# Final RMSNorm of a decoder trunk: row transposes moved in among the last products, token sums of two tiles on TensorE

**Profile.** The page is one execution under the profiler, slowest core; times in us unless marked ns, Lnnn a source line. Parts: engine busy times, 40 slices in busy tenths (PEclk is TensorE's granted clock), DMA queues, the critical chain, the costliest instruction groups (busy, mean ns, idle before and its releaser), DMA issues.

```text
span 2677.8 us, 40182 instructions
## 1 busy us (share of the span) xinstructions
PE 2571.4 (96%) x16087; PEld 2512.0 (94%) x16087; DVE 1195.8 (45%) x1999; ACT 622.2 (23%) x1280; POOL 622.3 (23%) x317
## 2 busy tenths in 40 slices
PE   7889999999998999999799999999999999999997
PEld 6889999999998899998799999999999999999997
DVE  5867566656753344344412315543132142234434
ACT  5735545445552211111000000110010010010112
POOL 2421121212111111120322323432121112213421
PEclk9999999999999999999899999999999999999998
DMA  4212122212201342551613112111111111111211
GB/s 154 81 51 65 44 66 67 65 34 74 63 19 42 108 55 78 99 88 36 116 45 106 55 39 106 47 41 47 48 40 48 48 40 48 40 48 40 72 40 68
DMA packets 235324, 165.35 MB, mean 62 GB/s; under 512 B 23211, under 2 KB 222443, under 8 KB 235151
## 3 DMA queue, kind: packets, MB, share of 16 engines
q1 hardware_dynamic: 216374, 154.69, 20.8%
q10 hardware_dynamic: 18832, 8.95, 2.1%
HBM read 135.84 MB, written 27.76 MB: 61 GB/s over the span
## 4 chain that ended last, share of the span: by engine, by line
PE 49%; DVE 1%; DMA 1%; issue 1%; POOL 0%; ACT 0%; DVEq 0%; ACTq 0%
PE bank L236 43%; PE bank L248 4%; DMA t_w_raw<-in_w_in_dram 1%; PE bank L2801 1%; PE bank L2839 0%; POOL t_w_lo L223 0%; DVE hlo L2972 0%; DVE hhi L2969 0%; DVE t_rhi L2938 0%; PE bank L2707 0%; DVE t_rlo L2941 0%; DVE hraw L3117 0%; DVE t_x L3038 0%; POOL hlo L2665 0%; DVE hlo L3106 0%
## 5 line engine op out<-in xcount | busy, mean ns | idle before, releaser
L236 PE MATMUL bank<-hhi,c_lo 128*128 128x384 f32 (+1 forms) x1392 | 490.9, 353 | 13.9 <-POOL c_lo L223 7.6
L223 POOL TENSOR_TENSOR t_w_lo<-t_w_raw,t_w_hi 128x1024 fp32r<-128x1024 f32 x110 | 266.4, 2422 | 878.5 <-DVE t_w_hi L218 878.5
L236 PE MATMUL bank<-hhi,c_hi 128*128 128x384 f32 (+1 forms) x1392 | 457.1, 328 | 0.0
L236 PE MATMUL bank<-hlo,c_hi 128*128 128x384 f32 (+1 forms) x1392 | 456.9, 328 | 0.0
L236 PE MATMUL bank<-t_rhi,t_w_lo 128*128 128x384 f32 (+1 forms) x1248 | 408.5, 327 | 2.5 <-issue 2.5
L236 PE MATMUL bank<-t_rhi,t_w_hi 128*128 128x384 f32 (+1 forms) x1248 | 408.0, 327 | 0.0
L236 PE MATMUL bank<-t_rlo,t_w_hi 128*128 128x384 f32 (+1 forms) x1248 | 407.9, 327 | 0.0
L236 PE MATMUL bank<-hhi,t_w_lo 128*128 128x384 f32 (+1 forms) x1176 | 384.1, 327 | 16.3 <-POOL t_w_lo L223 16.3
L236 PE MATMUL bank<-hhi,t_w_hi 128*128 128x384 f32 (+1 forms) x1176 | 384.2, 327 | 0.0
L236 PE MATMUL bank<-hlo,t_w_hi 128*128 128x384 f32 (+1 forms) x1176 | 384.1, 327 | 0.0
L236 PEld LDWEIGHTS bank<-hhi,c_lo 128*128 128x128 f32 x1392 | 263.4, 189 | 19.4 <-POOL c_lo L223 8.1
(11 more groups left out here) (377 smaller groups left out, 3542.9 us busy)
## 6 DMA issues: line engine op xcount, KB each, us to landing
b_w_raw<-in_w_in_dram SPq DMA_DIRECT2D x36, 512.0 KB, 4.0
t_w_raw<-in_w_up_dram SPq DMA_DIRECT2D x32, 512.0 KB, 3.9
t_w_raw<-in_w_down_dram SPq DMA_DIRECT2D x32, 512.0 KB, 3.5
a_w_raw<-in_w_in_dram SPq DMA_DIRECT2D x22, 512.0 KB, 5.2
t_w_raw<-in_w_in_dram SPq DMA_DIRECT2D x14, 512.0 KB, 3.7
b_gam<-ROWS_B SPq DMA_DIRECT2D x8, 576.0 KB, 5.1
b_kb<-ROWS_B SPq DMA_DIRECT2D x8, 576.0 KB, 3.8
b_eg<-ROWS_B SPq DMA_DIRECT2D x8, 576.0 KB, 4.9
```

The lines of the kernel that those rows point to most:

```text
L223: pool.tensor_tensor(self.lo[j % 2][:, 0:kt, :], self.raw[j % self.rs][:, 0:kt, :], self.hi[j % 2][:, 0:kt, :], ALU.subtract).then_inc(sel ...
L236: ins = pe.matmul(out, a[:, k, :], b[:, k, :], start=(start and k == 0 and i == 0), stop=(stop and k == kt - 1 and i == 2))
```

**Timings so far.**

| | us |
|---|---|
| median of 3 runs | 2679.91 (2675.44 to 2683.99) |
| the profiled execution | 2679.54, span 2677.8 |
| TensorE matmul busy in the span | 2571.4 (96%) |
| VectorE, ScalarE, GpSimd busy | 1195.8, 622.2, 622.3 |

**Reference program.**

```python
def _rmsnorm(x, g):
    xf = x.astype(jnp.float32)
    y = xf * lax.rsqrt(jnp.mean(xf * xf, axis=-1, keepdims=True) + EPS)
    return (y * g.astype(jnp.float32)).astype(x.dtype)

    ...
    x = x + jax.nn.sigmoid(_rmsnorm(x, g_ple) @ w_pg) * (p @ w_pp)
    return x, C, n, m, S, conv_buf

    ...
    y_prompt = _rmsnorm(xp, g_final)
    y_sample = _rmsnorm(xs, g_final)
```

**Modification.** Each slab m gets its own transposes (`rows`): as soon as the slab has its gain, TensorE turns its nine blocks into side banks (two banks, three groups, so that the third group of a slab waits for the first to be read), and ScalarE copies them back over the slab's place in XM (the 64 sample tokens go to Y8), all unscaled. For slabs 0 to 6 this stands in TensorE's order between a gate product and a value product: `rows(m - 1)` follows gate m+1 and precedes value m. The last gate product is split around the value product of slab 6. The last slab is squared and multiplied by its gain in three groups, and VectorE copies its turned blocks. Its squares are no longer added by GpSimd: TensorE sums ACC2 (slabs 0 to 6) and V (slab 7) in one accumulation, 18 matmul calls where there were 9. After the sums each chunk is scaled whole from SBUF to SBUF, odd chunks on ScalarE, even ones on VectorE, and is then stored.

```diff
@@ -2479,8 +2479,8 @@
             B = Banks(psum[0:6], dense, sem, "t_main")
             sums = [("sum", i, g) for i in range(2) for g in range(NG)]
             NQ = 3 * H_B // 4
-            SB = Banks(psum[6:8], [("co", q) for q in range(NQ)] + sums + [("p", t) for t in range(6)] + [("token", 2)],
-                       sem, "t_side")
+            SB = Banks(psum[6:8], [("co", q) for q in range(NQ)] + sums + [("p", t) for t in range(6)] +
+                       [("tr", m, g) for m in range(KT) for g in range(NG)], sem, "t_side")
             with ExitStack() as st:
                 sb = sbuf_in(st)
                 WS = Weights(sb, sem, "t_w", per=2)
@@ -2552,6 +2552,24 @@
                 upd = event("t_update", NG)
                 y = event("t_y", KT)
                 rt = event("t_final_rms", 4)
+                sq7, y7 = event("t_last_square", NG), event("t_last_gain", NG)
+                scaled_a, scaled_v = event("t_scaled_act", NCH), event("t_scaled_dve", NCH)
+                TOKEN = (S_END, ("dense", 0, 0))
+                Y8 = flat_lo[0:NB * NS, 7 * T:7 * T + D]
+
+                def by_act(c):
+                    return c % 2 == 1
+
+                def turned_pieces(m, g):
+
+                    a, w = GROUPS[g]
+                    n = w // L * L
+                    whole = [(XM[:, m, a:a + n], slice(0, P), slice(0, n))]
+                    return whole + ([(Y8[:, m * P:m * P + P], slice(0, w - n), slice(n, n + P))] if w > n else [])
+
+                def unscaled(c):
+                    return XM[:, :, c * L:c * L + L] if c < NC else Y8.rearrange("p (m e) -> p m e", e=P)
+
                 s_co = landed("t_conv_stored", 2)
                 s_y = landed("t_y_stored", NCH)
 
@@ -2622,8 +2640,10 @@
                                 sp.dma_start(prow[0:NB * NS, NC, :], p_sample[0].rearrange("b t e -> (b t) e")).then_inc(s_p.sem, 16)
                                 sp.dma_start(PPRAW, w_pp[0].rearrange("(k p) n -> p k n", p=P)).then_inc(s_pp.sem, 16)
                         for c in range(NCH):
-                            for u in range(2):
-                                B.taken(sp, S_END + c // 3, dense[2 * (c % 3) + u])
+                            if by_act(c):
+                                wait(sp, scaled_a, 0, c // 2 + 1)
+                            else:
+                                wait(sp, scaled_v, 0, c // 2 + 1)
                             if c < NC:
                                 sp.dma_start(y_prompt[0, c * L:c * L + L, :], yrow(c)).then_inc(s_y.sem, 16)
                             else:
@@ -2683,7 +2703,8 @@
                         for m in range(KT):
                             if m < KT - 2:
                                 WS.split_lo(pool, S_PLE + m // 2 + 1, m % 2)
-                            squares(2, m)
+                            if m < KT - 1:
+                                squares(2, m)
 
                     @block.tensor
                     def _(pe):
@@ -2813,31 +2834,49 @@
                                 w = L if c < NC else NB * NS
                                 ins = pe.transpose(bank[:, i * L:i * L + w], prow[0:w, c, e * P:e * P + P], ident[0:w, 0:w])
                             SB.filled(ins, ("p", t))
-                        for m in range(KT):
-                            if m + 1 < KT:
-                                ple_gate(m + 1, range(1, NG) if m == 0 else range(NG))
+                        def rows(m, groups=range(NG)):
+
+                            for g in groups:
+                                if m < KT - 1:
+                                    wait(pe, y, 0, m + 1)
+                                else:
+                                    wait(pe, y7, 0, g + 1)
+                                a, w = GROUPS[g]
+                                bank = SB.claim(pe, 0, ("tr", m, g))
+                                for i, o in enumerate(range(a, a + w, L)):
+                                    n = min(L, a + w - o)
+                                    ins = pe.transpose(bank[0:n, i * P:i * P + P], XM[:, m, o:o + n], ident[:])
+                                SB.filled(ins, ("tr", m, g))
+
+                        def token_sums():
+
+                            bank = B.claim(pe, *TOKEN)
+                            for i in range(NCH):
+                                n = L if i < NC else NB * NS
+                                for x in (ACC2, V):
+                                    ins = pe.matmul(bank[0:n, i:i + 1], x[:, i * L:i * L + n], ones[:, 0:1], start=x is ACC2, stop=x is V)
+                            B.filled(ins, TOKEN[1])
+
+                        for m in range(KT - 2):
+                            ple_gate(m + 1, range(1, NG) if m == 0 else range(NG))
                             if m == 0:
                                 for b in range(2):
                                     SB.taken(pe, 0, ("p", 4 + b))
                                 wait(pe, pplo, 0, 1)
+                            else:
+                                rows(m - 1)
                             ple_value(m)
-                        wait(pe, y, 0, KT)
-                        for c in range(NCH):
-                            w = L if c < NC else NB * NS
-                            if c == 3:
-
-                                wait(pe, acc_[2], 0, KT - 1)
-                                bank = SB.claim(pe, 0, ("token", 2))
-                                for i in range(NCH):
-                                    n = L if i < NC else NB * NS
-                                    ins = pe.matmul(bank[0:n, i:i + 1], ACC2[:, i * L:i * L + n], ones[:, 0:1], start=True, stop=True)
-                                SB.filled(ins, ("token", 2))
-                            for u in range(2):
-                                slot = dense[2 * (c % 3) + u]
-                                bank = B.claim(pe, S_END + c // 3, slot)
-                                for k in range(4):
-                                    ins = pe.transpose(bank[0:w, k * P:k * P + P], XM[:, 4 * u + k, c * L:c * L + w], ident[:])
-                                B.filled(ins, slot)
+                        ple_gate(KT - 1, range(1))
+                        rows(KT - 3)
+                        ple_value(KT - 2)
+                        ple_gate(KT - 1, range(1, NG))
+                        rows(KT - 2)
+                        ple_value(KT - 1)
+                        wait(pe, acc_[2], 0, KT - 2)
+                        rows(KT - 1, range(2))
+                        wait(pe, sq7, 0, NG)
+                        token_sums()
+                        rows(KT - 1, range(2, NG))
 
                     @block.scalar
                     def _(act):
@@ -2909,12 +2948,22 @@
                                 if m:
                                     wait(act, upd, m - 1, g + 1)
                                 act.activation(SG[:, a:a + w], V2[:, a:a + w], ACT.Tanh, scale=0.5).then_inc(gsig.sem, 1)
-                            wait(act, upd, m, NG)
-                            dst = ACC2 if m == 0 else V[:]
+                            if m:
+                                for g in range(NG):
+                                    src = SB.read(act, 0, ("tr", m - 1, g))
+                                    for dst, p, x in turned_pieces(m - 1, g):
+                                        ins = act.activation(dst, src[p, x], ACT.Copy)
+                                    SB.release(ins, ("tr", m - 1, g))
                             if m > 1:
                                 wait(act, acc_[2], 0, m - 1)
-                            act.activation(dst, XM[:, m, :], ACT.Square).then_inc(sq_[2].sem, 1)
-                        src = SB.read(act, 0, ("token", 2))
+                            if m == KT - 1:
+                                for g, (a, w) in enumerate(GROUPS):
+                                    wait(act, upd, m, g + 1)
+                                    act.activation(V[:, a:a + w], XM[:, m, a:a + w], ACT.Square).then_inc(sq7.sem, 1)
+                            else:
+                                wait(act, upd, m, NG)
+                                act.activation(ACC2 if m == 0 else V[:], XM[:, m, :], ACT.Square).then_inc(sq_[2].sem, 1)
+                        src = B.read(act, *TOKEN)
                         for i, (n, cols) in enumerate(((P, slice(0, NC)), (NB * NS, slice(NC, NCH)))):
                             act.activation(RT[0:n, cols], src[0:n, cols], ACT.Ln, scale=1.0 / D, bias=eps[0:n, :]).then_inc(rt.sem, 1)
                         for i, (n, cols) in enumerate(((P, slice(0, NC)), (NB * NS, slice(NC, NCH)))):
@@ -2922,10 +2971,11 @@
                             act.activation(RT[0:n, cols], RT[0:n, cols], ACT.Exp, scale=-0.5).then_inc(rt.sem, 1)
                         wait(act, rt, 0, 4)
                         for c in range(NCH):
-                            w = L if c < NC else NB * NS
```

(49 more changed lines are left out.)

**Predicted.** TensorE, busy 80.40 of 80.40 us, sets the last stage's pace, followed by a serial end and stores at the DMA's rate. Terms +9.8 - 8.9 - 0.5 = +0.4 us give 2680 us, between 2674 and 2685 us.

**Effect.** About level: a run takes 0.20% more time than it did.

| | before | after |
|---|---|---|
| median of 20 runs each, us | 2678.12 (2675.23 to 2683.99) | 2682.63 (2679.94 to 2689.82) |
| ratio | | 1.0020, 95% interval 1.0013 to 1.0026 |
| the profiled execution, us | 2679.54, span 2677.8 | 2681.20, span 2679.4 |

The kernel is slower by 0.2%, 4.5 us between the medians: inside the 0.3% that the forecast took as no change, but the whole interval lies above 1, so the loss is real. (A ratio here is the estimate from all runs, with its interval, and need not equal the quotient of the two medians.) The runs of one kernel spread over some 10 us, the longer ones with a mean granted clock of 0.980 to 0.982 over the execution and the shorter ones with 0.983 to 0.986; the shorter ones alone have medians of 2676.2 (18 of the 29 runs of the kernel before that were timed beside the experiments) and 2681.3 us (13 of 20), 5.1 us apart.

The account below looks back on a forecast made before the run.

Parts of the forecast that it names:

- the 0.3% that the forecast took as no change: Whole kernel: time within 0.3% of before, chance 0.88; faster by over 0.3% 0.06, slower 0.06.
- +9.8 us for the transposes: TensorE's full stream in the last stage: transposes of seven slabs at 1.4 us a slab, 9.8 us in all.
- -8.9 us up to the first store: Serial end, last value product to first store: 9.5 us instead of 18.4, from 2.5, 4.1 and 2.9 us.
- -0.5 us from faster scaling: Stores at the end: faster scaling fills the DMA sooner, about -0.5 us; the 10.8 us of stores stay.
- The doubled sums: Token sums after the last value product: twice as many, 4.1 us, within the 9.5 us before the first store.
- 1.4 us a slab, 9.8 us in all: Each slab's rows on TensorE: nine transposes 0.9 us, third group's bank wait some 0.5 us more.
- its slow case: Slabs' bank waits and ScalarE copies cost 2.5 us, not 1.4, sums at lower clock: some 10 us, 2690 us; slower 0.06.

**Why the forecast held, and where its sum was too small.**

**Main cause.** The change moves the transposes of seven slabs out of the end, where TensorE mostly waits (busy 14.4 of 33.2 us), into the stretch of the products, from the first value product to the end of the last, where TensorE is busy without a gap (95.16 of 95.16 us). There they are paid in full. With these transposes and their copies alone left out, that stretch took 95.16 us, exactly as before the change, and the kernel 2667.23 us (ratio to before 0.9956); in the four profiled kernels that have them it took 105 to 110 us. The end, all that follows, became shorter by 7 to 10 us, less than the 13.1 us that the transposes cost at the full clock.

**The forecast.** It named this mechanism: +9.8 us for the transposes, -8.9 us up to the first store, -0.5 us from faster scaling, +0.4 us in all, and 2680 us within 2674 to 2685. Measured were 2682.63 us, inside the range, and +4.5 us between the medians, ten times the sum. That 2680 comes so near is in part luck: it starts from 2679.91 us, a median of three runs that lay 1.8 us above the median of 20 (2678.12).

**What held.** The forecast put the rows of a slab at 0.9 us of transposes and 0.5 us of waiting for a bank. Slabs 0 to 4 took 1.5 us each (period of a slab 16.34 us against 14.84), and with the third group of transposes moved behind the next value product 1.0 us was left (15.83 us). It put the time from the last product to the first store at 9.5 instead of 18.4 us: 9.3 us with extra transposes in the waits ahead of the sums, 9.5 with the third groups moved, but 12.2 in the profile after, whose sums ran mostly at half the clock. The doubled sums were put at 4.1 us: 3.8 to 4.1 us in the three executions that kept the clock for all or nearly all of them. From the first issue of a store to the end it takes 14.0 us (14.8 before), so the 0.5 us expected from faster scaling was 0.8.

**The step that failed: seven slabs at the price of one.** "1.4 us a slab, 9.8 us in all" is about right for slabs 0 to 4 (7.5 us together). Slabs 5 and 6 cost 5.6 us (13.1 - 7.5, at the full clock) instead of 2.8, for two reasons that lie in the order around them:

- The rows of slab 5 cost 3.3 us (from its value product to that of slab 6 it is 10.48 us at the full clock, 7.17 us without the inner rows). They stand behind one group of a gate product, not three, and wait 1.57 us for their gain. The gain is late because it now starts together with GpSimd's add of the squares: 3.14 us, where it took 0.78 alone. With GpSimd adding only 16 columns it took 0.84 us, the wait was gone and slab 5 cost 1.5 us. The profile before already had this price: there only the last slab's gain starts beside an add (2650.26 and 2650.30 us) and takes 3.10 us, and the change moves each gain to that place. The Trainium skill, SBUF — State Buffer, "SBUF: two separate sides", says that VectorE and GpSimd share a pair of SBUF ports; where VectorE's instruction runs in a two-port mode, or reads two inputs from SBUF, whichever starts first holds the pair for its whole instruction and the other waits. The trace agrees in size: 3.14 us is little less than the 2.51 us of the add and the 0.78 us of the gain. It shows neither the mode nor which of the two held the ports: the gain is recorded as starting 0.04 us ahead of the add.
- The third group of slab 6 (2.2 us for the slab) waits 0.97 us, not 0.34. In the trace ScalarE has a gate's tanh until 2649.19 us, ahead of the copies that empty the first bank; no run changed this order.

**The term that was not in the sum: the clock.** In the profile after, TensorE's granted clock fell from 1.00 to 0.50 (2.4 to 1.2 GHz) twice: after the 1.57 us wait, where the next value product took 4.78 us instead of 3.2, and after the waits of 0.83 and 0.69 us ahead of the sums, which took 6.70 us instead of 3.8 to 4.1. The forecast named a lower clock only in its slow case. It is no fixed price: the same 1.57 us wait left the clock at 1.00 in the execution with extra transposes ahead of the sums, and the waits of 0.83 and 0.69 us cost the clock almost at once in two of the four executions that have them, and only near the end of the sums in the other two. The Trainium skill, TensorE: Matmul & The Clock Gate, "Part 1: The HAM clock gate", says that the place where the clock changes varies between runs of one kernel; it says so of the rise, and the traces here show it of the fall.

**The sum as measured.** Products and end together took 128.33 us before the change, 131.4 with the clock held (108.2 + 23.2) and 135.9 in the profile after (109.7 + 26.2). So with the clock held the change costs 13.1 us and gives back 10.0, +3.1 us where the forecast had +0.4; slabs 5 and 6, 2.8 us dearer than in the forecast, are about this difference. The two falls of the clock add 1.4 us in the products and 3.0 us in the end, +7.5 us in all. The 4.5 us between the medians lie between the two. How often the clock falls at these two places in the timed runs no trace shows, and that part stays open.

**What to carry to other kernels.**

Before moving work into an earlier stage, read the busy row of that stage for the engine that does the work: at 95.16 of 95.16 us every moved microsecond is paid there, and the move gains only the waiting that it removes from the end (here 7 to 10 us against 13). Price each place where the moved work lands, not one and multiply: the places at a stage's edges have other neighbours, and cost about twice as much here (2.8 us a slab against 1.5). Before moving an instruction behind an event that also starts another engine, look in the profile for a place where the two already run side by side: here such a place showed the gain at four times its time.

**What the runs showed of the hardware.**

- VectorE's multiply of 128x1088 float32 from SBUF to SBUF took 0.78 us alone, 3.14 us when GpSimd's add of 2.51 us started within 0.04 us of it, and 0.84 us beside a GpSimd add of 0.22 us.
- With the same short waits of 0.83 and 0.69 us TensorE's clock fell to 0.50 in two executions within 1.0 us of the first sums, and in two others stayed up for nearly all of the sums. From start to start a sum instruction took 0.11 us at 1.00 and 0.21 us at 0.50.
- Transposes of 128x128 float32, each with a new stationary tile, ran at 0.10 us each at the full clock. Stores that filled the DMA moved 394 to 416 GB/s in stretches of 1.6 to 2 us before the change and 418 to 422 GB/s after it.
